# A hybrid decoder layer on eight cores: fewer waits on TensorE, and another order of the first loads

## The diff under test

Of TensorE's waits, those are left out that an earlier wait of TensorE, or a later semaphore value of the same engine, implies; of the weights' waits one stays for each matrix. SyncE loads four small constants first, then waits for the first x tile, and only then loads the rotary table and the big constants. GpSimd no longer issues the own tokens' x at once ahead of head 3's weights, but one part behind each pair of weights, from head 3's to head 5's.

```diff
+    const_first = Sig(nc, "const_first", tab, 16)
         def part(hh, k):
-            e.wait_ge(*wr_ready("own", hh, m))
+            if k in (0, Q0, K0, K0 + 6):
+                e.wait_ge(*wr_ready("own", hh, m))
         def k_transpose(hh, c):
-            for w in copied("k", hh, c):
-                e.wait_ge(*w)
+            if c == 0:
+                for w in copied("k", hh, c):
+                    e.wait_ge(*w)
         def sample_transpose(hh):
-            for m in "qk":
-                for w in copied(m, hh, 8):
-                    e.wait_ge(*w)
+            for w in copied("k", hh, 8):
+                e.wait_ge(*w)
         def state_update(hh, c):
             e.wait_ge(*PB.emptied("ktok", hh, c))
-            e.wait_ge(*PU.emptied("own", hh, c))
         def scores(hh, c):
-            for m in "qk":
-                for w in copied(m, hh, c):
-                    e.wait_ge(*w)
         def output(hh, c):
-            for j in range(2):
-                e.wait_ge(*act_step("sbf", hh, c, j))
+            e.wait_ge(*act_step("sbf", hh, c, 1))
...
-            if not ret:
-                e.wait_ge(*dve_step("qsc", hh, c))
         def outer(hh, t):
-            e.wait_ge(*dve_step("kmb", hh, t))
-            e.wait_ge(*PU.emptied("own", hh, 8))
+            if t == 0:
+                e.wait_ge(*dve_step("kmb", hh, t))
     # VectorE
-        e.wait_ge(*const_sp("all"))
+        e.wait_ge(*const_first("all"))
         e.wait_ge(*cs_in("pre"))
         for hh in range(8):
             for c in range(8):
                 prefix_keys(hh, c)
                 if hh and c == 1:
                     prefix_state(hh - 1)
+            if hh == 0:
+                e.wait_ge(*const_sp("all"))
     # ScalarE
-        e.wait_ge(*const_sp("all"))
+        e.wait_ge(*const_first("all"))
     # GpSimd
         for hh in range(8):
-            if hh == 2:
-                for i, (t0, nn) in enumerate(FMB):
-                    e.dma_start(out=XT[:, :, t0:t0 + nn], in_=xt_own[:, :, t0:t0 + nn]).then_inc(xt_in["own"][i].done("xt", i), 16)
             if hh < 7:
                 load_w("pre", hh + 1, "k")
                 load_w("pre", hh + 1, "v")
+            if 2 <= hh < 5:
+                t0, nn = FMB[hh - 2]
+                e.dma_start(out=XT[:, :, t0:t0 + nn], in_=xt_own[:, :, t0:t0 + nn]).then_inc(xt_in["own"][hh - 2].done("xt", hh - 2), 16)
     # SyncE
-        for out, in_ in ((SQ, c_sq), (RMASK, c_rmask), (SM, c_small), (GNW, gnw_d), (BG, ...), (NSM, st_n)):
-            e.dma_start(out=out, in_=in_).then_inc(const_sp.done("part"), 16)
-        e.dma_start(out=MS0, in_=st_m).then_inc(const_sp.done("all"), 16)
-        e.dma_start(out=CSP, in_=cs_pre_d).then_inc(cs_in.done("pre"), 16)
+        for out, in_ in ((GNW, gnw_d), (BG, ...), (MS0, st_m)):
+            e.dma_start(out=out, in_=in_).then_inc(const_first.done("part"), 16)
+        e.dma_start(out=SM, in_=c_small).then_inc(const_first.done("all"), 16)
+        e.wait_ge(*xt_in["pre"][0]("xt", 0))
+        e.dma_start(out=CSP, in_=cs_pre_d).then_inc(cs_in.done("pre"), 16)
+        for out, in_ in ((SQ, c_sq), (RMASK, c_rmask)):
+            e.dma_start(out=out, in_=in_).then_inc(const_sp.done("part"), 16)
+        e.dma_start(out=NSM, in_=st_n).then_inc(const_sp.done("all"), 16)
```

More of the change, by code:

```diff
@@ L1504, in sp @@
     def sp(e):
-        for out, in_ in ((SQ, c_sq), (RMASK, c_rmask), (SM, c_small), (GNW, gnw_d), (BG, bass.AP(bg_d.tensor, 0, [[0, 128], [1, 8]])),
-                         (NSM, st_n)):
+        for out, in_ in ((GNW, gnw_d), (BG, bass.AP(bg_d.tensor, 0, [[0, 128], [1, 8]])), (MS0, st_m)):
+            e.dma_start(out=out, in_=in_).then_inc(const_first.done("part"), 16)
[3 more added lines that the diff above has]
+        for out, in_ in ((SQ, c_sq), (RMASK, c_rmask)):
             e.dma_start(out=out, in_=in_).then_inc(const_sp.done("part"), 16)
-        e.dma_start(out=MS0, in_=st_m).then_inc(const_sp.done("all"), 16)
-        e.dma_start(out=CSP, in_=cs_pre_d).then_inc(cs_in.done("pre"), 16)
+        e.dma_start(out=NSM, in_=st_n).then_inc(const_sp.done("all"), 16)
         e.wait_ge(*PS.filled("kv", 7, 7))
```

## The program it belongs to

```python
proj = einsum('btd,de->bte', x, w_in)          # q, k, v, gate of 4 + 4 heads, 8 scalar gates
rq, rk = rotary(rq), rotary(rk) * 256 ** -0.5
ret_o, S_new = retention(rq, rk, rv, S_ret)                 # 4 heads, chunks of 128
h, C_new, n_new, m_new = mlstm(mq, mk, mv, ig, lf, C, n, m) # 4 heads, chunks of 128
mix = concat(head_norm(ret_o) * silu(rg), head_norm(h) * sigmoid(mo)) @ w_out
x1 = layer_norm(ALPHA * x + mix)
ff = square(relu(x1 @ w_ff1)) @ w_ff2
x2 = layer_norm(ALPHA * x1 + ff + (p @ w_pe) * sigmoid(x1 @ w_pe_gate))
```

## The kernel as it stood

| what | number |
|---|---|
| time, median of 3 runs | 2351.01 us (2343.29 to 2500.61) |
| profiled execution | 2340.38 us, its slowest core's span 2338.7 us |
| TensorE busy / VectorE / ScalarE | 2137.2 us (91%) / 1007.8 (43%) / 579.4 (25%) |
| chain that ended last | PE 78%, DMA 7%, DVE 5%, issue 5%, ACT 3% |
| granted clock, mean of the slowest core | 0.954 |
| DMA busy share, 0 to 60 us | 0.98, at 170 GB/s |

### Profiler output for the unedited kernel

One profiled execution on the slowest core, in us unless ns is written; L12 is line 12 of the kernel. 1 busy time (PEld: TensorE's weight loads), 2 busy tenths in 40 slices (PEclk: granted clock), 3 DMA queues, 4 the chain that ended last, 5 costly groups with the idle time before them and its releaser, 6 DMA issues.

```text
span 2338.7 us, 43288 instructions; the slowest of 8 cores (2317.4 to 2338.7 us)
## 1 busy us (share of the span) xinstructions
PE 2137.2 (91%) x14658; PEld 1389.9 (59%) x14658; DVE 1007.8 (43%) x2394; ACT 579.4 (25%) x1294; POOL 239.7 (10%) x414
## 2 busy tenths in 40 slices
PE   4979999998899988975998999999999999999895
PEld 2534476666566655652555666666666666666564
DVE  1232124556545554555476532333333333332378
ACT  0101102533435435363234211101010010101135
POOL 2310021121200000001000000000000000000000
PEclk9989999999999989975999999999999999999998
DMA  9563353754745556338823534444444444444612
GB/s 170 86 104 73 72 108 97 178 135 117 165 118 153 134 104 137 106 94 185 209 53 60 91 64 76 78 74 73 76 76 76 73 74 77 76 73 74 108 41 106
DMA packets 119954, 236.41 MB, mean 101 GB/s; under 512 B 10274, under 2 KB 90274, under 8 KB 112194
## 3 DMA queue, kind: packets, MB, share of 16 engines
q0 software_dynamic: 38016, 144.40, 36.2%
q1 hardware_dynamic: 46914, 55.68, 7.9%
q10 hardware_dynamic: 34816, 33.56, 4.6%
HBM read 333.75 MB, written 44.24 MB: 162 GB/s over the span
## 4 chain that ended last, share of the span: by engine, by line
PE 78%; DMA 7%; DVE 5%; issue 5%; ACT 3%; ACTq 0%; POOL 0%; DVEq 0%; SPq 0%; another core or an unknown queue 0%; POOLq 0%
PE ps L633 19%; PE ps L642 15%; PE ps L414 9%; PE ps L420 9%; PE ps L377 9%; PE ps L594 4%; PE ps L619 3%; PE ps L657 2%; PE ps L654 2%; DMA arena<-w_in_t 2%; DMA n_p<-arena 2%; PE ps L499 1%; PE ps L511 1%; DMA arena<-xt_pre 1%; DMA C_s<-arena 1%
## 5 line engine op out<-in xcount | busy, mean ns | idle before, releaser
L633 PE MATMUL ps<-arena 128*128 128x384 bf16 (+1 forms) x3072 | 452.6, 310 | 0.0
L633 PEld LDWEIGHTS ps<-arena 128*128 128x128 bf16 x3072 | 300.6, 98 | 150.8
L642 PE MATMUL ps<-arena 128*128 128x384 bf16 (+1 forms) x2304 | 339.5, 310 | 3.1 <-issue 3.1
L642 PEld LDWEIGHTS ps<-arena 128*128 128x128 bf16 x2304 | 225.0, 98 | 117.7 <-issue 4.7
L420 PE MATMUL ps<-arena 128*128 128x256 bf16 (+1 forms) x2304 | 290.5, 283 | 0.2
L377 PE MATMUL ps<-arena 128*128 128x512 bf16 x1024 | 228.4, 385 | 46.9 <-DMA arena<-xt_pre 29.4
L1375 ACT ACTIVATE arena<-ps 128x384 f32<-128x384 f32 (+1 forms) x192 | 88.3, 460 | 706.0 <-PE ps L633 706.0
L420 PEld LDWEIGHTS ps<-arena 128*128 128x128 bf16 (+1 forms) x2304 | 224.4, 101 | 52.4 <-issue 15.7
L1150 DVE TENSOR_TENSOR arena<-arena 128x384 bf16<-128x384 f32 (+1 forms) x192 | 99.8, 520 | 354.0 <-ACT arena L1375 354.0
L414 PE MATMUL ps<-arena 128*128 128x384 bf16 (+1 forms) x1536 | 239.6, 311 | 0.0
L1163 DVE TENSOR_TENSOR arena<-arena,ps 128x384 f32<-128x384 f32 (+1 forms) x288 | 148.3, 515 | 200.2 <-PE ps L642 159.5
(11 more groups left out here) (185 smaller groups left out, 2024.7 us busy)
## 6 DMA issues: line engine op xcount, KB each, us to landing
arena<-w_ff_t POOLq DMA_DIRECT2D x128, 512.0 KB, 6.2
arena<-w_in_t POOLq DMA_DIRECT2D x48, 1024.0 KB, 10.4
arena<-st_ret SPq DMA_DIRECT2D x64, 256.0 KB, 3.8
retS_s<-arena ACTq DMA_DIRECT2D x64, 256.0 KB, 3.3
arena<-st_C SPq DMA_DIRECT2D x64, 256.0 KB, 3.0
C_s<-arena ACTq DMA_DIRECT2D x64, 256.0 KB, 2.7
arena<-xt_own SPq DMA_DIRECT2D x8, 1040.0 KB, 15.2
arena<-w_out_t POOLq DMA_DIRECT2D x16, 512.0 KB, 10.9
```

The source lines that it names most:

```text
L633: ins = e.matmul(PF.t[b][:, 0:nn], W[:, kt, :], X1T[:, kt, t0:t0 + nn], start=(kt == 0), stop=(kt == 15))
L642: ins = e.matmul(PF.t[b][:, 0:nn], W[:, fl, (dt % 2) * 128:(dt % 2) * 128 + 128], HT[:, s % 2, fl, t0:t0 + nn], start=(fl == 0), stop=(fl ...
```

## Measured

The edit saved 0.69% of the run time.

The changed kernel takes 2328.56 us (median) against 2343.29 us; the ratio is 0.9931, with a 95% interval from 0.9912 to 0.9949. 2343.29 us times 0.0069 is 16 us gained.

The account below looks back on a forecast made before the run. The prediction took transfers to decide in the prefix stage and TensorE itself to be the chain elsewhere. Its terms, 17 + 1 + 10 = 28 us off 2347 us, gave 2319 us, range 2298 to 2338 us.

Parts of the forecast that it names:

- The order of x and weights: Prefix stage, head 3: with its weights ahead of the own tokens' x, the 16.89 us idle goes; about 17 us gained.
- the slow restart: Prefix head 3 after the pause: 32 matmuls took 9.33 us against 6.91 us later in the chain; another 2.4 us gained.
- gave back 2 us: After prefix head 3: 2 us taken off the gain for banks that VectorE still holds.
- The constants: Kernel start: first tile some 5 us earlier, but head 1 still waits for its weights; about 1 us stays.
- The waits: TensorE: some 900 met waits removed at 0.01 to 0.02 us each, 9 to 18 us, partly lost; about 10 us gained.

## Afterwards

### Why the prediction was right on the whole, and wrong about the waits

The main cause of the gain is the order of one queue. Before, 4.3 MB of x for the own tokens, issued from 96.2 us and not needed until 295 us, stood ahead of prefix head 3's weights in GpSimd's queue; TensorE stood still for those weights, 15.7 us in the mean of the cores (12.9 to 18.6). With the own x alone moved behind the weights, and nothing else changed, the own stage began 18.4 us earlier and the kernel took 0.9939 [0.9911, 0.9968] of its time, 14 of 2346 us; the whole change took 0.9931 [0.9912, 0.9949].

**The order of x and weights: predicted 17 us, found 18 at the start of the own stage and 14 in the time.** The prediction took the 16.89 us of idle time before head 3, 2.4 us for the slow restart behind it, and gave back 2 us. The wait vanished whole and no new one took its place up to the own stage. The restart came too: behind the pause the first 32 matmuls had taken 9.33 us, without it 7.07 us. The granted clock shows it, in the view of the engines' busy time by stretch, three lines of before, then the whole stretch before and after (the third number from the end is the granted clock):

```profile
136.00:138.00 2.00, 0.00 (x0) 0.00 (x0) 1.26 (x2) 0.00 (x0) 0.00 (x0) 0.50 1.11 180
...
148.00:150.00 2.00, 2.00 (x6) 0.75 (x5) 0.00 (x0) 0.00 (x0) 0.00 (x0) 0.50 1.07 172
...
152.00:154.00 2.00, 2.00 (x11) 0.94 (x10) 0.09 (x1) 0.37 (x1) 0.00 (x0) 1.00 0.61 127
```

```profile
120.00:180.00 60.00, 43.11 (x230) 23.88 (x229) 19.76 (x37) 3.73 (x10) 8.84 (x20) 0.86 0.59 93
```

```profile
120.00:180.00 60.00, 60.00 (x327) 32.86 (x326) 28.07 (x75) 5.25 (x15) 13.92 (x28) 1.00 0.77 110
```

TensorE ran dry at 130.46 us; while it stood still the clock fell to 0.50, which is 1.2 GHz, and it was still there when head 3 started at 147.34 us. From 152 us it was back at 2.4 GHz. Without the pause it stayed at 2.4 GHz throughout.

**The constants: predicted 1 us gained, found a loss.** The prediction said that the earlier start would be absorbed by head 1's weights, which land behind the same bytes. It was more than absorbed: TensorE began 5.1 us earlier in the mean, and head 1 began 1.7 us later than before. The bytes explain it at most in part: in the first 24 us the slowest core had moved 3.20 MB instead of 3.81, but by 60 us 10.20 against 10.19; in the mean of the cores 0.16 MB were missing then, about 1 us at 170 GB/s. What the prediction left out is what the earlier start sets off. TensorE was through with head 0 sooner, head 2's weights were issued at 57.17 us instead of 61.15, and head 1's weights, which had landed at 62.52 us, landed at 64.25 beside them. That sharing delayed them is likely and was not tried by itself. With only the constants reordered the kernel was slower, 1.0025 [1.0011, 1.0038]; the later start of the own stage accounts for 1.1 us of that, the rest was not located.

**The waits: predicted 10 us, found none. This is the step that failed.** The prediction compared groups of different shapes, 0.04 us lost per group behind one wait and 0.05 us behind two, and called the difference, 0.01 us, the price of a second wait that is already met; for the 0.02 us between short groups it had no row. It was not the price: the same twelve groups take 28.32 us with one wait (in ten of them), with two, and with five. With the 904 waits left out and nothing else changed the time was 1.0011 [0.9991, 1.0030] of that before. In mid-stage, in head 2, one stretch from a transposition of the heads' output to the next is alike to 0.01 us; these are lines of the timeline of before and then of after:

```profile
603.25 0.28 PE L521 MATMUL ps<-arena 128*128 128x128 bf16 x2
...
613.49 0.28 PE L521 MATMUL ps<-arena 128*128 128x128 bf16 x2
```

```profile
590.75 0.28 PE L519 MATMUL ps<-arena 128*128 128x128 bf16 x2
...
601.00 0.28 PE L519 MATMUL ps<-arena 128*128 128x128 bf16 x2
```

That is 10.24 us before and 10.25 us after. In these traces a wait that is already met is passed while a group of 16 matmuls ahead of it streams. The Trainium skill, page "TensorE: Matmul & The Clock Gate", section "Step-by-step: what each phase is for", says that the sequencer takes the next instruction as soon as it has handed one to the array; the trace agrees, with 28.32 us whether one, two or five waits stand ahead of a group, though the page speaks there of matmuls and gives no price of a wait. The cover has an end: with the implied waits put in four times the kernel took 1.0249 [1.0216, 1.0281] of its time, 20 ns for each added wait in the mean, lost around the short groups.

One view of before could have warned. The table of who waited for whom lists "issue" idle, which no semaphore explains. TensorE's entries in the own stage (line, total us, times, longest), of before and then with the waits four times:

```profile
PE ps L343 <- issue: 1.7, 1, 1.7
...
PE ps L499 <- issue: 0.2, 1, 0.2
```

```profile
PE ps L502 <- issue: 18.0, 26, 1.8
...
PE ps L421 <- issue: 10.7, 36, 1.9
...
PE ps L475 <- issue: 8.9, 9, 1.2
...
PE ps L453 <- issue: 7.3, 13, 3.6
```

Where met waits cost much they appear here, 45 us in four lines; before, there were 1.9 us in all. The table leaves out pauses of up to 0.15 us, in which a cost of 0.01 or 0.02 us a wait would hide. Added up from the traces over the own stage, in the mean of the cores, these are 2.9 us before and 1.7 us both after and with the waits alone left out. So there was about 1 us to win in such pauses, not 10.

**The sum.** Predicted 17 + 1 + 10 = 28 us, measured 16. The part that was sized by a wait seen in the trace came out right; the one sized by a difference of hundredths, multiplied by 900, did not. The measured time lies in the predicted range because the range was wide: 2319 us with the 10 us of the waits put at nothing is 2329 us, still inside it.

**What does not close.** The three parts' ratios multiply to 0.9975, the whole gives 0.9931. The cores' spans of the executions that these ratios go by say it more sharply. Their mean over the eight cores is 2329.9 us before (in the runs taken with the parts; the profiled execution taken with the whole change has 2330.8); 15.3 us less with the own x alone, 0.1 us less with the waits alone, 5.2 us more with the constants alone, which makes 10.2 us less; the whole change has 16.7 us less. The executions of one kernel differ in this mean by 1.4 to 2.4 us (standard deviation, 4 to 13 executions each), so the 6.5 us between are more than noise. In the profiled executions they do not lie ahead of the own stage (18.4 us earlier from x, 0.5 from the waits, 1.1 later from the constants make 17.8, against 16.1) but in it: it lasts 816.1 and 816.4 us where x or the constants alone are moved, 813.0 us with all three parts. So the constants' loss is not seen in the whole. That the waits are worth nothing is shown for the loads in the order of before; whether leaving them out saves some microseconds once the loads are moved, or the two orders of loads make up for each other, is open. The kernel with both orders of loads and all waits, which would tell, was not run.

### What to carry to other kernels

Look for the first wait of the busiest engine on a transfer, and read what stands ahead of that transfer in its queue: bytes not needed until much later, issued early "to be ready", cost as much as the wait, and the restart at the lower clock besides. Before leaving out waits that are implied, look whether the engine shows idle time that no semaphore explains, short pauses included; where it shows next to none, there is next to nothing to win. A first load that lands earlier gains nothing if the engine soon stands before another load that does not, and an engine that runs ahead also sets off later loads earlier: here TensorE started 5.1 us earlier, and head 1 began 1.7 us later.

### What was not expected of the hardware

A wait already met is free on TensorE behind 16 matmuls even five at a time (28.32 us for twelve groups either way), and becomes visible behind two short ones: with five waits the next group starts 0.42 us after them, with two 0.11 us. And in before, after and the three kernels with one part of the change, TensorE pauses once, in the middle of a group of matmuls with no wait inside, when the first interleaved head begins; its length is 0.4 to 4.5 us over the cores. With the waits as before the pause falls into the matmuls of the gate columns; with the waits left out it falls into the projection behind them. These are the two halves of that projection in the timeline of after:

```profile
347.22 0.85 PE L422 MATMUL ps<-arena 128*128 128x256 bf16 x3
351.63 2.96 PE L422 MATMUL ps<-arena 128*128 128x256 bf16 x13 [3.56 <-issue]
```

With the waits four times no pause of this kind shows at this place. So it moves with the number of instructions ahead of it; what causes it was not tried.
